# The chunk matrices' unit diagonal is put in by TensorE instead of GpSimd

## The diff under test

The 16 GpSimd sums, their semaphore and the wait for it are left out, so the tiles hold M alone; W of level 3 waits for VectorE's write of them instead. In each W step, ahead of the four products of a 64-row half of two tiles, two matmuls (one per tile) multiply the 64x64 unit by the unit repeated four times and write 256 columns of the bank; the four products are then accumulated on it.

```diff
@@ -973,9 +973,6 @@
             pool.wait_ge(late_loaded, 16)
             for d in range(2):
                 g.tensor_tensor(eighths[:, d], tri(d, False, True), const(C_EIGHTS), ALU.mult).then_inc(masks_ready, 1)
-
-            def g_add(to, other):
-                return nc.gpsimd.tensor_tensor(to, to, other, ALU.add)
 
             pool.wait_ge(h_ready, H_BEFORE[norm_number("mlp", DEPTH - 1)] + 8)
             pool.dma_start(cst[:, C_SPREAD:NCONST], t["solve"][:, 0:NCONST - C_SPREAD]).then_inc(solve_loaded, 16)
@@ -1007,13 +1004,6 @@
                 g.memset(raw[:, :, 0:1], 0.0)
                 last = g.memset(raw[:, :, PADW - 1:PADW], 0.0)
             last.then_inc(pads_zeroed, 1)
-            for what, g, *at in rwkv_steps():
-                if (what, *at) != ("NT", 1):
-                    continue
-                emptied(pool, ("NT", g, 1, 1))
-                pool.wait_ge(blocks_solved, g + 1)
-                for tile in range(4):
-                    g_add(mt_of(tile), rep(ident, 4)).then_inc(unit_added, 1)
             for j in range(8):
                 pool.wait_ge(gated, 8 * DEPTH + j + 1)
                 gg = ar(E_G + 512 * (j % 2), 2, SEQ)
@@ -1800,7 +1790,7 @@
                     banks = [start((what, g, lev, tile), i) for i, tile in enumerate(pair)]
                     if what == "W":
                         if lev == 3:
-                            pe.wait_ge(unit_added, 4 * g + pair[1] + 1)
+                            emptied(pe, ("NT", g, 1, 1))
                         emptied(pe, ("back", g, pair[1]) if lev == 3 else ("T", g, lev - 1, pair[1]))
                     elif lev > 2:
                         emptied(pe, ("W", g, lev, pair[1]))
@@ -1821,10 +1811,17 @@
                     near = near_far(d)[0]
                     sides = [HALVES, HALVES[::-1]] if (what, lev) != ("T", 5) else [(near, near)]
                     for side in sides:
+                        if what == "W":
+                            for i in range(2):
+                                units = ident[side[i], side[i]]
+                                nc.tensor.matmul(banks[i][side[i], 0:256].rearrange("p (a b) -> p a b", b=64), units,
+                                                 units.unsqueeze(1).to_broadcast([64, CT, 64]), start=True, stop=False)
                         for p in range(CT):
                             mms = []
                             for i, tile in enumerate(pair):
-                                mms.append(product(banks[i][side[i], 64 * p:64 * p + 64], [operands(tile, p, side[i])]))
+                                a, c = operands(tile, p, side[i])
+                                mms.append(nc.tensor.matmul(banks[i][side[i], 64 * p:64 * p + 64], a, c, start=what != "W",
+                                                            stop=what != "W" or p == CT - 1))
                     for mm in mms:
                         finish(mm)
                 elif what == "pick":

```

More of the change, by code:

```diff
@@ L769, in build @@
         inverse_begun, state_scaled, state_done = sem("inverse_begun"), sem("state_scaled"), sem("state_done")
-        solve_loaded, unit_added, blocks_solved = sem("solve_loaded"), sem("unit_added"), sem("blocks_solved")
+        solve_loaded, blocks_solved = sem("solve_loaded"), sem("blocks_solved")
         bonus_in, y_done, y_squared, gate_in, yrw_ready = (sem("bonus_in"), sem("y_done"), sem("y_squared"),
```

## The program it belongs to

```python
for d, reverse in enumerate(SCAN_DIRECTIONS):
    decay, k_mod, a_vec, b_vec = rwkv_direction(k, lw, la, p, d)
    S, y_d = rwkv_scan(decay, k_mod, v_h, a_vec, b_vec, r_h, states0[d], reverse)
...
    def step(S, inp):
        w_t, k_t, v_t, a_t, b_t = inp[:5]
        sa = jnp.einsum('bhij,bhj->bhi', S, a_t)
        S = S * w_t[:, :, None, :] + sa[..., None] * b_t[:, :, None, :] + v_t[..., None] * k_t[:, :, None, :]
        y = jnp.einsum('bhij,bhj->bhi', S, inp[5]) if emit else None
        return S, y

    S, ys = lax.scan(step, state0, xs, reverse=reverse)
```

## The kernel as it stood

| what | value |
|---|---|
| measured, median of 3 | 2673.34 us |
| the profiled execution's own time | 2677.31 us |
| its span | 2675.5 us |
| TensorE matmuls busy | 2406.3 us (90%), 16714 records |
| VectorE / ScalarE / GpSimd busy | 947.7 / 510.9 / 147.0 us |
| the GpSimd sums of the unit (line 978) | 16, 20.4 us |
| chain that ended last, by engine | PE 66%, DMA 27%, DVE 5%, ACT 2% |

### One profiled run, no edit

How to read it: one execution, slowest core, us unless ns; L and a number is a source line. 1 busy time by engine, 2 the same in 40 slices (tenths; PEclk the granted TensorE clock), 3 DMA queues, 4 the chain that set the end, 5 groups by cost and what they waited for, 6 DMA issues and landing times.

```text
span 2675.5 us, 39261 instructions
## 1 busy us (share of the span) xinstructions
PE 2406.3 (90%) x16714; PEld 1739.6 (65%) x16714; DVE 947.7 (35%) x1712; ACT 510.9 (19%) x1072; POOL 147.0 (5%) x142
## 2 busy tenths in 40 slices
PE   8999889999999899999999999998777777777776
PEld 6858678888858678887788998754433333333333
DVE  3757634322734522331577752231111111111112
ACT  2116310001116311001144521111000000000002
POOL 1310010000310020000000000100000000000000
PEclk9999899999999999999998999989787888878788
DMA  8346357546331354373100014679999999999998
GB/s 335 146 186 238 123 197 271 218 195 252 144 151 67 138 227 177 130 291 138 48 1 2 3 65 170 265 301 427 427 428 429 428 429 429 428 429 429 428 429 355
DMA packets 48783, 667.06 MB, mean 249 GB/s; under 512 B 5530, under 2 KB 5573, under 8 KB 7568
## 3 DMA queue, kind: packets, MB, share of 16 engines
q1 hardware_dynamic: 46928, 657.81, 60.1%
q0 software_dynamic: 1728, 7.38, 0.8%
HBM read 664.11 MB, written 1.05 MB: 249 GB/s over the span
## 4 chain that ended last, share of the span: by engine, by line
PE 66%; DMA 27%; DVE 5%; ACT 2%; issue 1%; DVEq 0%; SPq 0%
PE bank L2754 29%; PE bank L2730 22%; DMA arena<-exp_w 15%; DMA ring<-exp_w 11%; PE bank L2738 6%; PE bank L3026 2%; PE bank L2974 2%; DVE arena L2450 1%; PE bank L2742 1%; PE bank L1992 1%; DVE hT L2606 1%; PE bank L1887 1%; ACT arena L2376 0%; PE bank L2994 0%; PE bank L2771 0%
## 5 line engine op out<-in xcount | busy, mean ns | idle before, releaser
L2754 PE MATMUL bank<-hT,ring 128*128 128x256 f32 x2880 | 637.9, 381 | 3.7 <-ACT hT L2251 2.7
L2754 PEld LDWEIGHTS bank<-hT,ring 128*128 128x128 f32 x2880 | 545.3, 190 | 99.2 <-issue 21.2
L2738 PE MATMUL bank<-ring,arena 128*32 128x256 f32 (+1 forms) x2944 | 307.2, 566 | 126.5 <-DMA ring<-exp_w 112.9
L2738 PEld LDWEIGHTS bank<-ring,arena 128*32 128x32 f32 x2944 | 105.3, 127 | 298.5 <-issue 192.2
L2738 PE MATMUL bank<-arena 128*32 128x512 f32 (+1 forms) x1072 | 160.4, 732 | 79.3 <-DMA arena<-exp_w 78.5
L2754 PE MATMUL bank<-arena,ring 128*128 128x256 f32 x1024 | 225.2, 382 | 1.5 <-DVE arena L2688 1.5
L2730 PEld LDWEIGHTS bank<-vec,arena 128*128 128x128 f32 x1344 | 178.7, 213 | 71.9 <-issue 71.0
L2730 PE MATMUL bank<-arena 64*128 64x128 f32 (+4 forms) x1156 | 212.7, 385 | 4.4 <-ACT arena L1037 1.9
L2754 PEld LDWEIGHTS bank<-arena,ring 128*128 128x128 f32 x1024 | 194.9, 191 | 28.4 <-DVE arena L2688 1.9
L1623 DVE COPY arena<-bank 128x512 f32<-128x512 f32 x64 | 44.3, 692 | 466.6 <-PE bank L2738 466.6
L2730 PE MATMUL bank<-vec,arena 128*128 128x32 f32 (+2 forms) x1344 | 182.5, 288 | 3.4 <-DVE arena L2450 3.4
(11 more groups left out here) (344 smaller groups left out, 2190.9 us busy)
## 6 DMA issues: line engine op xcount, KB each, us to landing
ring<-exp_w SPq DMA_DIRECT2D x124, 2048.0 KB, 25.9
arena<-exp_w SPq DMA_DIRECT2D x65, 2048.0 KB, 26.4
ring<-w_in SPq DMA_DIRECT2D x38, 2048.0 KB, 8.0
ring<-ada_w SPq DMA_DIRECT2D x24, 2048.0 KB, 7.9
ring<-w_mlp_up SPq DMA_DIRECT2D x16, 2048.0 KB, 8.1
ring<-w_mlp_down SPq DMA_DIRECT2D x16, 2048.0 KB, 7.9
ring<-mod_w SPq DMA_DIRECT2D x12, 2048.0 KB, 7.7
ring<-w_out SPq DMA_DIRECT2D x6, 2048.0 KB, 7.6
```

What stands on the lines that cost most here:

```text
L2738: mm = nc.tensor.matmul(o, a, b, start=(start and i < 4), stop=(stop and i >= len(pairs) - 4))
L2754: mm = nc.tensor.matmul(b[:, i * SEQ:(i + 1) * SEQ], w[:, k, j * P:(j + 1) * P], rhs(k), start=(k == 0), stop=(k == count - 1))
```

## On the chip

Change in run time: +0.70%.

The kernel with the change took 2694.09 us (median of 8 runs, 2682.65 to 2697.09), the kernel before 2673.14 us beside it (8 runs): ratio 1.0070, 95% interval 1.0054 to 1.0087. It is slower by 21 us.

A forecast was written before the change was run, and what follows sets the result against it. TensorE was taken to set the pace in the scan, passing its loss to the end almost one to one. With 0 us saved and 24 x 0.87 = 21 us added, the forecast was 2694 us, range 2686 to 2702.

The forecast's parts named there:

- The price of a W step: In each of 24 scan W steps on TensorE, the added unit matmuls were taken to cost 0.87 us, 21 us in all.
- Both halves of the reasoning: W-step price: a 256-column record costs 0.23 us, and eight records go two at a time on different quadrants, 4 x 0.23.
- the loss reaches the end almost one to one: Expert weights wait for buffers TensorE's work frees, so its scan gain or loss moves the end almost one to one.
- 0 us saved: Removing four GpSimd sums per group (5.39 us) saves nothing: the first W step behind them is not held up.
- the 3.8 us that the prediction counted as TensorE's idle time: TensorE's idle time in three stretches between about 1380 and 1560 us; it may hide a little of the added matmuls.
- its sentence on the other outcome: 2669.5 us if matmuls slip into seemingly busy TensorE time and the idle 3.8 us came from operands held behind the sums.

## Afterwards

### Why the prediction was right, and the step of it that was not

**The main cause.** The change is slower because it puts 96 matmuls of 256 columns on TensorE, the engine that sets the pace in the RWKV scan. The first W step went from 0.98 us to 1.85 us, and in all 24 of them each pair of unit matmuls put 0.43 to 0.49 us ahead of the products behind it: 24 x 0.87 = 20.9 us. The scan, from the first W step to the first gate projection, went from 210.97 us to 231.58 us. With these matmuls added to the kernel before and GpSimd's sums kept, the kernel took 2693.19 us, as with the whole change (2694.09 us against 2673.14 us).

**The price of a W step was right.** It was taken as 0.87 us, from the 0.23 us of a 256-column record in a projection, two records at a time on different quadrants. That sum gives 0.93 us; the step from there to 0.87 us had no row behind it, and that it met the measured 0.87 us to the hundredth is luck (0.93 us would have made the loss 22.3 us). Both halves of the reasoning were borne out. With 64 columns in each matmul instead of 256 the loss was 6.7 us, so it is mainly the columns and not the count of matmuls that are paid; with both matmuls of a pair on the same quadrant it was 40.6 us, so the pairs of the change do overlap. The Trainium skill says in "TensorE: Matmul & The Clock Gate", section "The mechanism", that the weights of one row group can be loaded while a matmul on another is running, so that matmuls on different tiles of the array overlap. The trace agrees, by 0.87 us a step on two quadrants against 1.61 us on one; the two quadrants differ in their rows and in their columns, so no run here shows which of the two it takes.

**That the loss reaches the end almost one to one was right.** The weight load that waits through the scan for a buffer waited 316.1 us instead of 295.5 us, and behind the scan both kernels took 1076 us to the end.

**The step that failed is "0 us saved".** The prediction read the sums of the first group, saw the next W step start without a wait for GpSimd, found GpSimd nowhere as a releaser, and priced their removal at nothing. With the sums left out and no matmuls in their place the kernel took 2668.08 us beside 2673.66 us: they had cost 5.6 us, and those of the second group alone all of it (2667.97 us without them, beside 2673.84 us). With zeros added in place of the unit it took 2672.75 us, so the time of the sums is what costs and not the values. They acted through VectorE. Four VectorE operations (tensor_scalar, 128x256) that run beside the second group's sums took 4.21 us, and 1.13 us without them; what VectorE had to take out of PSUM behind them came late, and TensorE stood still for 1.94 us, which the profile puts down to "issue". So half of the 3.8 us that the prediction counted as TensorE's idle time was the sums' doing, as its sentence on the other outcome had allowed. Singly, the three operations that began beside a sum took 1.35 to 1.40 us, about one sum each (1.27 to 1.33 us), and the one that began ahead of the sums 0.345 us. The Trainium skill says in "SBUF — State Buffer", section "Who interferes with whom", that tensor_scalar can run in a mode that takes a pair of ports which VectorE shares with GpSimd, and that the second one to issue then waits until the first is done. The trace agrees as far as it goes, by these lengths; it shows neither the mode nor the ports.

**Why the total came out all the same.** That the miss of 5.6 us did not show in the total is luck too. With the unit matmuls in place, leaving out the sums gained nothing clear of the noise: 2694.09 us without them and 2693.19 us with them. (Counted in full, the 5.6 us would have made the forecast 2688 us, still within its range.) The profiles suggest why, but do not prove it: the stop of 1.94 us is gone from the trace after the change, and the clock took the gain back. The granted clock in stretches of 15 us, in the profile of before (columns: PE, PEld, DVE, ACT, POOL busy, granted clock as a share of 2.4 GHz, DMA share, GB/s):

```profile
1410.00:1425.00 15.00, 13.12 (x186) 11.53 (x186) 11.48 (x21) 7.81 (x21) 0.00 (x0) 0.95 0.01 2
1425.00:1440.00 15.00, 15.00 (x182) 13.52 (x181) 11.20 (x29) 7.29 (x16) 1.43 (x2) 0.93 0.01 2
1440.00:1455.00 15.00, 13.06 (x212) 12.60 (x214) 7.75 (x16) 2.63 (x7) 3.67 (x3) 0.66 0.01 2
```

The same in the profile after the change:

```profile
1410.00:1425.00 15.00, 15.00 (x234) 13.34 (x230) 11.79 (x22) 5.78 (x15) 0.00 (x0) 1.00 0.01 2
1425.00:1440.00 15.00, 13.12 (x124) 11.58 (x122) 7.71 (x15) 5.79 (x13) 0.00 (x0) 0.65 0.00 1
1440.00:1455.00 15.00, 15.00 (x154) 13.55 (x156) 7.56 (x27) 3.63 (x8) 0.00 (x0) 0.78 0.01 2
```

The timeline after the change, where the clock fell:

```profile
1428.08 2.62 PE L2727 MATMUL bank<-arena 64*128 64x128 f32 x32 [1.88 <-ACT arena L1027]
...
1430.63 3.67 PE L1884 MATMUL bank<-arena,ring 128*128 128x64 f32 x16
```

It fell behind the one stop that was left, a wait of 1.88 us for ScalarE: from 1430 to 1445 us it stood at 0.50, that is 1.2 GHz, and the 16 records of 64 columns took 3.67 us, where 16 of the same shape took 2.00 us at full clock (with the second group's sums left out of the kernel before). In the kernel before it fell behind the second stop, the one of 1.94 us, and stood at 0.50 from 1445 to 1452 us. The stretches without sums or unit matmuls:

```profile
1410.00:1425.00 15.00, 13.11 (x191) 11.75 (x190) 9.93 (x22) 7.55 (x18) 0.00 (x0) 1.00 0.00 1
1425.00:1440.00 15.00, 15.00 (x284) 13.65 (x282) 9.87 (x33) 6.34 (x15) 0.00 (x0) 1.00 0.01 3
1440.00:1455.00 15.00, 15.00 (x359) 13.68 (x352) 12.75 (x27) 9.38 (x20) 0.00 (x0) 1.00 0.02 4
```

Taking one minus the granted clock times 15 us as clock lost, it is (0.05 + 0.07 + 0.34) x 15 = 6.9 us before, (0.35 + 0.22) x 15 = 8.6 us after, and none without sums or matmuls; elsewhere in the scan the clock was full in all three. The scan of the kernel with neither took 1583.43 - 1380.40 = 203.03 us:

```profile
1380.40 1.15 PE L2720 MATMUL bank<-ring 64*64 64x64 f32 x32
...
1583.43 7.17 PE L2744 MATMUL bank<-hT,ring 128*128 128x256 f32 x32
```

The other rows of the table come from their profiles in the same way. Each scan less TensorE's stops and the lost clock, in us:

| kernel | scan | stops | clock lost | what is left |
|---|---|---|---|---|
| before | 210.97 | 3.82 | 6.9 | 200.3 |
| the change | 231.58 | 1.88 | 8.6 | 221.1 |
| sums kept, unit matmuls added | 232.90 | 3.16 | 8.6 | 221.1 |
| neither sums nor unit matmuls | 203.03 | 1.89 | 0 | 201.1 |
| sums of zeros, no unit matmuls | 208.03 | 3.81 | 3.5 | 200.7 |
| second group's sums left out, no unit matmuls | 204.71 | 1.88 | 1.7 | 201.1 |

What is left is 20.0 to 20.8 us more with the matmuls than without, whether the sums are there or not, 0.83 to 0.87 us for each W step. In these profiles the change took away 1.9 us of stop, and got 1.7 us more of lost clock: so the net was the matmuls' price. The lost clock is the loose part. The kernel that adds zeros has the same sums and the same two stops as the kernel before and lost 3.5 us where that lost 6.9 us, so the 1.7 us are less than two profiles can differ by.

**What stays open.** The table rests on one profile of each kernel, and the one without sums or matmuls (2661.85 us) is the fastest of its 10 executions, so its clock at full may be better than is usual. The mean granted clock of every execution is on record: one minus it, times the span, is 178 us of clock lost in the mean for the kernel before (20 executions), 183 us for the change (8), 179 us with sums and unit matmuls (5) and 175 us with neither (10), uncertain by 1 to 3 us each. Between before, the change and neither the direction is that of the table; its size is not settled. Why a stop of 1.88 us was followed by a low clock after the change, and not in the kernel with neither, which has that stop too, was not tried. The changed kernel's executions (2682.65 to 2697.09 us) differ in the main by their clock, 0.935 to 0.937 in two of the three fastest and 0.930 to 0.933 in the other five, but one of 2688.13 us had 0.931, and what sets the clock of an execution stays open.

### What to carry to other kernels

A constant that another engine adds at leisure is not free when it is moved into matmuls of the engine that sets the pace: price it by the columns that it streams, with records of the same width, and check on which quadrants it overlaps (20 us here, 40 us without overlap). Before work on GpSimd is called free, look at how long VectorE's operations take beside it and not only at who waits for GpSimd: here four of them went from 1.13 us to 4.21 us, and four sums cost 5.9 us of the whole (a gain that did not show beside the unit matmuls). An idle time of the pacing engine that is put down to "issue" should be held against what VectorE finished just then.

### What the runs showed of the hardware

A GpSimd sum of two SBUF operands beside VectorE's tensor_scalar operations (128x256, float32, SBUF to SBUF) slowed four of them from 1.13 us to 4.21 us, three of them from 0.35 us to 1.35 to 1.40 us each, about the length of one sum. Removing a stop of 1.94 us on TensorE by leaving out the second group's sums brought 5.9 us in the whole (2667.97 us beside 2673.84 us); in that run's scan 1.7 us of clock were lost in the same stretch instead of 6.9 us, by the granted clock in its profile (0.89, 1.00, 1.00):

```profile
1410.00:1425.00 15.00, 13.12 (x187) 11.92 (x185) 10.19 (x17) 10.20 (x25) 0.00 (x0) 0.89 0.00 1
1425.00:1440.00 15.00, 15.00 (x206) 13.50 (x206) 11.30 (x35) 4.18 (x10) 0.00 (x0) 1.00 0.01 3
1440.00:1455.00 15.00, 15.00 (x372) 13.61 (x368) 10.86 (x23) 8.78 (x20) 0.00 (x0) 1.00 0.01 3
```

So in this pair of kernels a stop of TensorE of 1.94 us went with three times its length in the whole. In these two profiles the scan was 6.3 us shorter (204.71 us against 210.97 us), with 1.9 us of stop and 5.2 us of lost clock less; since the lost clock differs by 3 us between profiles with the same stops, how much of the gain is the clock's is not shown.
